# Distance pieces made first in the neighbourhood part; output stage reordered at its start and around its logits

### What does this kernel compute?

```python
def encoder_layer(h):                       # 2048 tokens x 1024, float32
    hn = rmsnorm(h, g_mix)
    q_na, k_na, v_na, q_df, k_df, v_df = split(hn @ w_in)
    o_na = rmsnorm(neighbourhood_attention(q_na * scale, k_na, v_na, na_rpb), g_na_out)   # 8 heads of 64
    # dist = abs(qpos - kpos); s = s - slope[head] * dist
    o_df = rmsnorm(differential_attention(q_df * scale, k_df, v_df, lam, slopes), g_diff_out) * (1 - lam_init)
    h = h + concat(o_na, o_df) @ w_out
    h = h + expert_choice_moe(rmsnorm(h, g_moe), w_router, w_gate, w_up, w_down)   # logits = x @ w_router
    h = h + sigmoid(rmsnorm(h, g_ple) @ w_ple_gate) * (p @ w_ple_proj)
    return rmsnorm(h, g_final)
```

### What was edited?

In `neighbourhood`, GpSimd makes all 8 distance pieces before it waits for the table; their absolute value and scaling stay where they were. In `mix_out`, ScalarE splits all of `w_out` before it copies the first transposes; VectorE runs the norm of tile 0 and the first half of that of tile 1 among its eight `w_out` remainders; the first products wait for one remainder at a time, and the transposes of tile 1 stand between the two halves of these products; the logits of a tile stand one step later, between the first transposes and the second ones.

```diff
@@ -679,6 +679,9 @@
                                    pattern=[[-CB, MID_ROWS]], channel_multiplier=1).then_inc(masked, 1)
             pool.wait_ge(masked, 5)
             pool.wait_ge(own_ready, 3)
+            for i in range(PARTS):
+                pool.iota(dist[:, i * PART:(i + 1) * PART], pattern=[[-1, PART]], base=SEQ - P - i * PART,
+                          channel_multiplier=1, allow_small_or_imprecise_dtypes=True).then_inc(dist_made, 1)
             inside_rows(0)
             queries(0, 1)
 
@@ -689,11 +692,7 @@
                         queries(h + 1, c)
                     inside_rows(h + 1)
                 i = n % UNITS
-                if h == 0 and i % 3 == 0 and i // 3 < PARTS:
-                    i = i // 3
-                    pool.iota(dist[:, i * PART:(i + 1) * PART], pattern=[[-1, PART]], base=SEQ - P - i * PART,
-                              channel_multiplier=1, allow_small_or_imprecise_dtypes=True).then_inc(dist_made, 1)
-                elif h == 0 and i % 3 == 2 and i // 3 < PARTS:
+                if h == 0 and i % 3 == 2 and i // 3 < PARTS:
                     alibi_part(0, i // 3)
                 elif h >= 1 and i < PARTS:
                     alibi_part(h, i)
@@ -1482,9 +1481,8 @@
 
 
             for k in range(KB):
-                if k == EARLY:
-                    step(0, 0, 0)
                 split_w(k)
+            step(0, 0, 0)
             run(act, step, 1)
 
         @block.vector
@@ -1493,7 +1491,7 @@
             dve.wait_ge(mix.gains_loaded, 16 * (1 + DIFF_HEADS))
             dve.tensor_scalar(g_heads[:, NA_W:D], g_heads[:, NA_W:D], 1.0 - LAM_INIT, None, ALU.mult).then_inc(gains_ready, 1)
 
-            def norm_o(n, b):
+            def sums_o(n):
 
                 dve.wait_ge(o_squared, n + 1)
                 if not isinstance(n, int) or n >= 1:
@@ -1509,6 +1507,8 @@
                 dve.tensor_scalar(o_ms[:, NG // 2:NG].rearrange("p (h a) -> p h a", a=2),
                                   o_pair[:, :].unsqueeze(2).to_broadcast([P, NG // 4, 2]), 0.5 / DH, EPS, ALU.mult, ALU.add
                                   ).then_inc(o_means, 1)
+            def scale_o(n, b):
+
                 dve.wait_ge(o_rsqrt, n + 1)
                 dve.tensor_tensor(o_in[b][:, :].rearrange("p (g d) -> p g d", d=DH),
                                   o_in[b][:, :].rearrange("p (g d) -> p g d", d=DH),
@@ -1516,19 +1516,26 @@
                 dve.wait_ge(o_scaled, n + 1)
                 dve.tensor_tensor(o_in[b][:, :], o_in[b][:, :], g_heads[:, :], ALU.mult).then_inc(o_normed, 1)
 
-            dve.wait_ge(gains_ready, 1)
-            norm_o(0, 0)
+            def norm_o(n, b):
+
+                sums_o(n)
+                scale_o(n, b)
+
             def split_w(k):
                 dve.wait_ge(whi_ready, k + 1)
                 dve.tensor_tensor(w_lo[:, k, :], mix.w_raw[:, k, :], w_hi[:, k, :].bitcast(F32), ALU.subtract
                                   ).then_inc(wlo_ready, 1)
 
+            def halves_lo(n, b):
+
+                for g in range(2):
+                    dve.wait_ge(othi_ready, 2 * n + (g + 1))
+                    dve.tensor_tensor(ot_lo[b][:, 4 * g:4 * g + 4, :], t_ps[:, g, :].rearrange("p (k t) -> p k t", t=P),
+                                      ot_hi[b][:, 4 * g:4 * g + 4, :].bitcast(F32), ALU.subtract).then_inc(otlo_ready, 1)
+
             def step(n, b, i):
                 if has(i, 0):
-                    for g in range(2):
-                        dve.wait_ge(othi_ready, 2 * n + (g + 1))
-                        dve.tensor_tensor(ot_lo[b][:, 4 * g:4 * g + 4, :], t_ps[:, g, :].rearrange("p (k t) -> p k t", t=P),
-                                          ot_hi[b][:, 4 * g:4 * g + 4, :].bitcast(F32), ALU.subtract).then_inc(otlo_ready, 1)
+                    halves_lo(n, b)
                 if has(i, 2):
 
                     dve.wait_ge(out_ready, n - 1)
@@ -1556,10 +1563,18 @@
                     dve.tensor_copy(logits[:, bass.ds(n - 4, 1), :].rearrange("p a e -> p (a e)"), l_ps[:, b, 0:E]
                                     ).then_inc(l_copied, 1)
 
-            for k in range(KB):
-                if k == EARLY:
-                    step(0, 0, 0)
+            sums_o(0)
+            for k in range(2):
                 split_w(k)
+            dve.wait_ge(gains_ready, 1)
+            scale_o(0, 0)
+            for k in range(2, EARLY):
+                split_w(k)
+            halves_lo(0, 0)
+            sums_o(1)
+            for k in range(EARLY, KB):
+                split_w(k)
+            scale_o(1, 1)
             run(dve, step, 1)
             dve.wait_ge(l_copied, TILES + 1)
 
@@ -1568,17 +1583,31 @@
             credit(pe, l_ready, 1)
             pe.wait_ge(consts, 2)
 
+            def turn_o(n, b, i):
+
+                pe.wait_ge(o_normed, n + 1)
+                for g in range(2):
+                    if g == 0 and (i is None or i >= 4):
+                        pe.wait_ge(hnt_ready, 2 * n - 6)
+                    elif g == 0 and i >= 1:
+                        pe.wait_ge(otlo_ready, 2 * n)
+                    for k in range(4 * g, 4 * g + 4):
+                        t = pe.transpose(t_ps[:, g, (k % 4) * P:(k % 4 + 1) * P], o_in[b][:, k * P:(k + 1) * P], ident[:, :])
+                    t.then_inc(turned, 1)
+
             def products(n, b, i):
 
                 c = 1 - b
                 pe.wait_ge(otlo_ready, 2 * n)
-                if i is not None and i == 1:
-                    pe.wait_ge(wlo_ready, KB)
                 if i is None or i >= 3:
                     pe.wait_ge(h_ready, n - 2)
                 for half in range(2):
                     cols = slice(half * BANK, (half + 1) * BANK)
+                    if i is not None and i == 1 and half == 1:
+                        turn_o(n, b, i)
                     for k in range(KB):
+                        if i is not None and i == 1 and half == 0:
+                            pe.wait_ge(wlo_ready, k + 1)
                         pe.matmul(out_ps[:, c, cols], ot_hi[c][:, k, :], w_hi[:, k, cols], start=(k == 0), stop=False)
                         pe.matmul(out_ps[:, c, cols], ot_hi[c][:, k, :], w_lo[:, k, cols], start=False, stop=False)
                         mm = pe.matmul(out_ps[:, c, cols], ot_lo[c][:, k, :], w_hi[:, k, cols], start=False,
@@ -1587,15 +1616,17 @@
 
             def step(n, b, i):
                 if has(i, 0):
-                    pe.wait_ge(o_normed, n + 1)
-                    for g in range(2):
-                        if g == 0 and (i is None or i >= 4):
-                            pe.wait_ge(hnt_ready, 2 * n - 6)
-                        elif g == 0 and i >= 1:
-                            pe.wait_ge(otlo_ready, 2 * n)
-                        for k in range(4 * g, 4 * g + 4):
-                            t = pe.transpose(t_ps[:, g, (k % 4) * P:(k % 4 + 1) * P], o_in[b][:, k * P:(k + 1) * P], ident[:, :])
-                        t.then_inc(turned, 1)
+                    if i != 1:
+                        turn_o(n, b, i)
+                if has(i, 4):
+                    pe.wait_ge(hnt_ready, 2 * n - 6)
+                    if i is not None and i == 4:
+                        pe.wait_ge(wr_loaded, 16)
+                    if i is None or i >= 6:
+                        pe.wait_ge(l_copied, n - 4)
+                    for k in range(KB):
+                        mm = pe.matmul(l_ps[:, b, 0:E], hnt[b][:, k, :], w_r[:, k, :], start=(k == 0), stop=(k == KB - 1))
+                    mm.then_inc(l_ready, 1)
                 if has(i, 3):
                     c = 1 - b
                     pe.wait_ge(hn_ready, n - 2)
@@ -1610,16 +1641,6 @@
                         t.then_inc(turned, 1)
                 if has(i, 1):
                     products(n, b, i)
-                if has(i, 3):
-                    c = 1 - b
-                    pe.wait_ge(hnt_ready, 2 * n - 4)
-                    if i is not None and i == 3:
-                        pe.wait_ge(wr_loaded, 16)
-                    if i is None or i >= 5:
-                        pe.wait_ge(l_copied, n - 3)
-                    for k in range(KB):
-                        mm = pe.matmul(l_ps[:, c, 0:E], hnt[c][:, k, :], w_r[:, k, :], start=(k == 0), stop=(k == KB - 1))
-                    mm.then_inc(l_ready, 1)
 
             run(pe, step)
```

### What does the profiler show before the change?

How to read it: one execution, slowest core, us unless ns; L and a number is a source line. 1 busy time by engine, 2 the same in 40 slices (tenths; PEclk the granted TensorE clock), 3 DMA queues, 4 the chain that set the end, 5 groups by cost and what they waited for, 6 DMA issues and landing times. The chain is left out here.

```text
span 3195.2 us, 49478 instructions
## 1 busy us (share of the span) xinstructions
PE 2960.6 (93%) x18187; PEld 2532.1 (79%) x18187; DVE 1602.6 (50%) x2954; ACT 1313.9 (41%) x1861; POOL 866.0 (27%) x825
## 2 busy tenths in 40 slices
PE   6999999599699999969997699999999999999698
PEld 5888888599477777757776499999999999999586
DVE  5111111387677777754444645555555555556244
ACT  4000000377577777762222334443434344444232
POOL 2321120432477777752212201100000010000100
PEclk9999999799899999989998899999999999999899
DMA  5322121554644444423334356666666666666342
GB/s 155 92 82 76 62 74 50 130 148 123 202 157 156 149 145 135 140 84 99 130 106 156 109 193 204 217 218 206 193 214 210 203 209 225 204 196 224 112 139 86
DMA packets 311642, 480.35 MB, mean 150 GB/s; under 512 B 50884, under 2 KB 239420, under 8 KB 302524
## 3 DMA queue, kind: packets, MB, share of 16 engines
q1 hardware_dynamic: 276944, 438.79, 42.1%
q0 software_dynamic: 9216, 33.56, 4.5%
q10 hardware_dynamic: 25324, 5.97, 0.9%
HBM read 385.41 MB, written 92.84 MB: 150 GB/s over the span
## 5 line engine op out<-in xcount | busy, mean ns | idle before, releaser
L2232 DVE TENSOR_TENSOR ex_w_lo<-gate_w_st,ex_w_hi 128x2048 fp32r<-128x2048 f32 x192 | 440.0, 2293 | 348.3 <-ACT ex_w_hi L2168 348.3
L2333 PE MATMUL ex_gu_ps<-ex_xt_hi,ex_w_hi 128*128 128x256 f32 x2048 | 574.3, 280 | 16.1 <-PE ex_y_ps L2354 11.3
L2334 PE MATMUL ex_gu_ps<-ex_xt_lo,ex_w_hi 128*128 128x256 f32 x2048 | 573.5, 280 | 0.0
L2335 PE MATMUL ex_gu_ps<-ex_xt_hi,ex_w_lo 128*128 128x256 f32 x2048 | 573.4, 280 | 0.0
L2168 ACT ACTIVATE ex_w_hi<-gate_w_st 128x2048 fp32r<-128x2048 f32 x192 | 367.4, 1915 | 319.2 <-PE ex_y_ps L2354 173.6
L2333 PEld LDWEIGHTS ex_gu_ps<-ex_xt_hi,ex_w_hi 128*128 128x128 f32 x2048 | 386.2, 189 | 22.9 <-issue 22.9
L2334 PEld LDWEIGHTS ex_gu_ps<-ex_xt_lo,ex_w_hi 128*128 128x128 f32 x2048 | 386.1, 189 | 0.0
L2335 PEld LDWEIGHTS ex_gu_ps<-ex_xt_hi,ex_w_lo 128*128 128x128 f32 x2048 | 386.1, 189 | 0.0
L429 PE MATMUL pr_out<-pr_h_hi,pr_w_all 128*128 128x512 f32 x1024 | 321.2, 393 | 14.1 <-DVE pr_h_lo L350 8.2
L1194 DVE CUSTOM_DVE_ANT_0 df_probs<-df_s_ps,df_bias,df_nmax 128x512 f32<-128x512 f32 x384 | 272.1, 747 | 96.4 <-issue 95.8
L2153 POOL DMA_INDIRECT h_res<-ex_y,ex_tokens_out x32 | 51.1, 1596 | 984.1 <-DVE ex_y L2265 937.0
(11 more groups left out here) (271 smaller groups left out, 5603.4 us busy)
## 6 DMA issues: line engine op xcount, KB each, us to landing
gate_w_st<-in_w_gate SPq DMA_DIRECT2D x64, 1024.0 KB, 5.2
gate_w_st<-in_w_up SPq DMA_DIRECT2D x64, 1024.0 KB, 5.4
gate_w_st<-in_w_down SPq DMA_DIRECT2D x64, 1024.0 KB, 4.9
df_bias<-alibi SPq DMA_DIRECT2D x63, 1024.0 KB, 5.2
feat_t<-pr_stage SPq DMA_DIRECT2D x64, 256.0 KB, 2.4
pr_wst<-in_w_in SPq DMA_DIRECT2D x12, 1024.0 KB, 6.3
pr_xt<-in_x SPq DMA_DIRECT2D x16, 512.0 KB, 4.1
v_tok<-pr_stage SPq DMA_DIRECT2D x32, 256.0 KB, 2.0
```

The source lines that it names most:

```text
L2232: dve.tensor_tensor(w_lo[r][:, :], w_st[r][:, :], w_hi[r][:, :].bitcast(F32), ALU.subtract).then_inc(wlo_ready, 1)
L2333: pe.matmul(dst, hi[:, k, cols], xt_hi[:, k, :], start=(k == 0), stop=False)
L2334: pe.matmul(dst, hi[:, k, cols], xt_lo[:, k, :], start=False, stop=False)
L2335: mm = pe.matmul(dst, lo[:, k, cols], xt_hi[:, k, :], start=False, stop=(k == KB - 1))
```

### How fast was the old version?

| | value |
|---|---|
| median of 3 runs | 3198.28 us |
| profiled execution: its time / its span | 3197.15 us / 3195.2 us |
| mean granted TensorE clock | 0.963 |
| TensorE busy | 2960.6 us (93%) |
| VectorE / ScalarE / GpSimd busy | 1602.6 / 1313.9 / 866.0 us |
| neighbourhood part, first instruction to last alibi transfer issued | 575.2 to 760.0 us |
| output stage: first instruction, first product | 1415.0 us, 1441.04 us |

### What was expected?

The prediction took the load of the values to bound the neighbourhood part and TensorE to pace the output stage's loop; 4.5 + 8 + 13 + 3 = 28.5 us gave 3170 us, between 3160 and 3180.

### What happened to the run time?

The kernel now needs 1.6% less time.

| | before | after |
|---|---|---|
| median | 3198.34 us | 3146.82 us (3145.77 to 3149.72) |
| ratio | | 0.9838, 95% interval 0.9823 to 0.9854 |
| span of the profiled execution | 3195.2 us | 3145.5 us |
| TensorE busy, mean granted clock | 2960.6 us, 0.963 | 2945.7 us, 0.966 |

A forecast was written before the change was run, and what follows sets the result against it.

The forecast's parts named there:

- The neighbourhood part: Neighbourhood part: ScalarE's 11.50 us wait for the first distance piece shrinks, bounded by the load of the values; gain about 4.5 us.
- the count of stalls: Neighbourhood part: one ScalarE stall was counted, 11.50 us until 598.45, for the first distance piece behind GpSimd's queries.
- The clock in the output stage's loop: Output stage's loop: light stretch shrinks from 4.8 to 3.7 us; a quarter of 12 us half-clock loss won, 3 us.
- The logits themselves: Output stage's loop: logits fill the wait ahead of the second transposes; twelve tiles at 1.1 us give 13 us.
- The start of the output stage: Output stage: first products start near 1427 instead of 1441.04, then tile 2's norm binds; gain 8 us, not 14.
- VectorE does not bind: Output stage's loop: VectorE's chain for the next norm ends about 13 us into a tile of 15.
- the later stages just move: Stages behind the output stage: they just start earlier, with no term of their own in the sum.
- the feared loss: Expert stage: granted clock falling by 0.03 over some 1,300 us would lose 39 us, giving about 3208 us.

### Why the forecast had the direction right and the size too small

The kernel became 51.5 us faster, where 28.5 us were forecast. The three parts, each put alone into the kernel before, gave 27.1 us (logits one step later), 15.4 us (distance pieces first) and 6.9 us (new start of the output stage), together 49.4 us. The intervals are about 5 us to either side for the first two and 3 us for the third, so the sum agrees with the whole, and no more can be said of how the parts act on each other. Two terms of the forecast's sum were far too small.

- **The neighbourhood part, forecast 4.5 us, measured 15.4 us.** The step that failed is the count of stalls. The forecast took the one wait of ScalarE of 11.50 us for a distance piece and saw rightly that the load of the values ends last behind it. But ScalarE waited twice, 21.9 us in all. The second time, 10.40 us at 636.66 us, the seventh piece stood in GpSimd's in-order stream behind sixteen query pieces and a table sum for the next head pair; behind ScalarE, TensorE stood for 9.51 us and VectorE for 9.73 us. This wait was won whole: from the first product with the values (2.3 us ahead) to the end of the part (13.8 us ahead) the changed kernel gained 11.5 us. With six of the eight pieces made ahead, the second wait stayed at 10.41 us and the kernel gained 2.6 us, within noise; with all eight, 15.4 us. The last two pieces are thus most of the gain of this part, 12.8 us. The wait that the forecast argued about gave 2.3 us in the trace of the changed kernel, where 4.5 were forecast (2.6 us in the medians, whose interval alone would allow the 4.5).
- **The clock in the output stage's loop, forecast 3 us, measured about 12 us.** The forecast saw that most tiles began their products at half clock after a stretch of small matmuls (transposes and logits) and counted a quarter of that loss as won, a share for which it had no row. That is the second step that failed, as all of it was won: the granted clock went from 0.89 in most stretches of 16 us to 1.00 in all of them, worth 11.6 of the 28.8 us that twelve tiles gained.
- **What lowered the clock** is the length of the stretch between two tiles' products, and not the wait of 1 us as such: the wait counts as length. The small matmuls themselves are the same before and after, only in another order. The part of a full-clock tile that is not products (the tile less 11.2 us, 48 matmuls at 0.234 us) was 4.9 us before, and the clock fell in most tiles; after, it was 3.5 us, and the clock held. When that part was lengthened to 5.3 us with a second set of logits and no wait at all, the clock fell again, to 0.79 to 0.93 in most stretches, and the kernel took 3187.91 us, 41.1 us more than the changed kernel. The added matmuls are about 23 us of it (thirteen times 1.79 us), and the rest is mostly clock. When only an eighth of the logits was computed in the kernel before, the waits of 1 us stayed, the part shrank to 3.3 us, and the clock was 1.00. The products were the same in all four kernels, so these runs do not separate the length of the stretch from its share of a tile. Nothing between 3.5 and 4.9 us was run. The clock was read in one trace of each kernel. The Trainium skill, "TensorE: Matmul & The Clock Gate", section "Loop structure matters more than you think", says that the loop nest decides whether matmuls stay warm, with a long idle wait for a DMA as its bad case. The traces agree on the loop nest, with 0.89 before and 1.00 after for the same matmuls; here the clock also fell with TensorE busy all the time, with small matmuls.
- **The logits themselves, forecast 1.1 us a tile, measured 1.43 us** (16.11 - 14.68, both at full clock). They fill the wait in front of the second transposes, and also a shorter one between their two halves, which the forecast left out: from the second transposes to the end of the products a tile took 12.29 us before and takes 12.10 us after. From the first transposes to the second ones, with the logits counted in, it took 3.82 us and takes 2.58 us, 1.24 us less. Over twelve tiles that is 17.2 us instead of 13.
- **The start of the output stage, forecast 8 us, measured 6.9 us alone.** The mechanism was right: the products start 13 us earlier in the stage, tile 2's norm then binds with 3.32 us of waiting, and tile 2's transposes come 8.3 us earlier. In the changed kernel's trace half clock behind that wait took 2.8 us back; in the trace of the start alone it did not. Why the clock fell in the one and not in the other stays open.
- **VectorE does not bind, and the later stages just move.** Right: from tile 4 on the loop shows no wait of TensorE, and from the first expert's down projection to the end the kernel took 1308.6 us before and 1307.6 us after. The clock of the expert stage, the feared loss, did not fall: 0.99 before and after.

The main cause of the 51.5 us is therefore the move of the logits (27.1 us alone, some 12 us of it clock), followed by the last two distance pieces (12.8 us).

### What carries over to other kernels?

Ask of every wait how many times it occurs before reasoning about one: a view that lists total, count and longest takes the place of the one row that a timeline window happens to show. An in-order engine that feeds a small thing to another one should make it before its long jobs, at every place where a long job comes. And when a loop alternates between dense products and small matmuls, look at the granted clock tile by tile: here 1.4 us less between the products of two tiles gave back all of the lost clock, 11.6 us beside 17.2 us of work and waits.

### What did the runs show of the hardware?

- The clock fell without idle time: with a second set of logits in the changed kernel, TensorE was 16.00 of 16.00 us busy in stretches with a granted clock of 0.79.
- The clock can fall or hold under the same instructions. Before, tiles with the same work took 16.11 us or 17.24 to 17.49 us, and with the second set of logits about 16.5, 18.0 or 19.6 us. In that kernel's ten runs time and clock go together: the fastest, 3179.99 us, had a mean granted clock of 0.967, the slowest, 3198.89 us, one of 0.958.
- At the half clock, 1.2 GHz, products of 512 columns started 0.43 us apart; at the full one, 2.4 GHz, they started 0.234 us apart. The Trainium skill, "TensorE: Matmul & The Clock Gate", section "Wait — 56ns, not 53.3ns?", states 426.7 ns cold and 215.7 ns warm from start to start at 512 columns. The cold figure agrees; the warm one is 18 ns short of these rows, and the measurement decides.
